# Norm sums in strips, a new order of a mixer's last groups, and turning moved behind the scores

## The diff under test

- The sums of squares go to four strips of 32 partitions, one for each quarter of the tokens, from one added tile instead of two. Variance, reciprocal and root are made on strips of 130 columns, and four more matmuls ("spread") copy the roots to all partitions, inside the next group, ahead of its fourth of eight feature tiles (ahead of the seventh in layer 0's mixer). ScalarE then copies them out of PSUM.
- The last norm adds its last pair of squares on TensorE and works that pair in two halves; the outputs are multiplied by the spread values straight from PSUM.
- In the mixer of layer 0: another order of the steps among its last four input groups, one turning of the sample outputs instead of two, the sample norm inside the last input group, and other places for the DVE and ScalarE work that belongs to them. ScalarE no longer waits for the copied sample rows ahead of the scan, and the last key turning (`rotate(3)`) is behind the first chunk's scores on DVE.
- In the attention the turning of the samples' latent queries is behind the keys and values; buffers are moved to make room.

```diff
         if h == 1:
             plan.step(("ret outer", 0))
             plan.step(("ret outer", 1))
+        if h == 2:
+            plan.step(("ret y", 0))
         if h < RH - 1:
             plan.step(("ret T", h + 1))
             plan.step(("ret S", h + 1))
-    plan.step(("ret y", 0))
+    plan.step(("ret outer", 2))
     hin(8)
+    plan.step("ret norm")
+    plan.step(("ret outer", 3))
+    hin(9)
     plan.step("ssm norm")
-    plan.step("ret norm")
-    plan.step(("ret yT", 0))
-    hin(9)
-    plan.step(("ret outer", 2))
-    plan.step(("ret outer", 3))
+    plan.step(("ret y", 1))
     plan.step("ret spread")
     hin(10)
-    plan.step(("ret y", 1))
+    plan.step("ret yT")
     plan.step("ssm spread")
     hin(11)
-    plan.step(("ret yT", 1))
-    plan.step(("hout", 0), 8)
-    plan.step("ret sample norm")
-    for g in range(1, 4):
+    for g in range(4):
         plan.step(("hout", g), 8)
 
...
     def pe_stats(pe, step, nn):
 
 
-        pe.wait_ge(squares_added, 4 * (nn + 1))
+        terms = [SQS[:]]
+        if nn == NN:
+            terms += [SQT[:, 0, :], SQT[:, 1, :]]
+        b0 = bank0(step)
+        for n, term in enumerate(terms):
+            if n:
+                pe.wait_ge(squares_done, 4 * nn + 3 + n)
+            else:
+                pe.wait_ge(squares_added, 4 * nn + (3 if nn == NN else 4))
+            for q in range(4):
+                mm = nc.tensor.matmul(PS[32 * q:32 * q + 32, b0, TH:TH + TQ], ONES[:, 0:32], term[:, q * TQ:(q + 1) * TQ],
+                                      start=n == 0, stop=n == len(terms) - 1)
+        mm.then_inc(stats_full, 1)
+
+    def pe_spread(pe, step, nn):
+
+        pe.wait_ge(root_done, nn + 1)
         b0 = bank0(step)
         for q in range(4):
-            for j in range(2):
-                mm = nc.tensor.matmul(PS[:, b0 + q, TH:TH + TQ], ONES, SQS[:, j, q * TQ:(q + 1) * TQ],
-                                      start=j == 0, stop=j == 1)
-        mm.then_inc(stats_full, 1)
+            mm = nc.tensor.matmul(PS[:, b0 + q, TH:TH + TQ], ONES[32 * q:32 * q + 1, :], VT[32 * q:32 * q + 1, 2, :],
+                                  start=True, stop=True)
+        mm.then_inc(spread_full, 1)
+
+    def spread_at(pe, at_k, step, nn):
+
+        return lambda k: pe_spread(pe, step, nn) if k == at_k else None
...
-            gemm(pe, (f, "in", 1), 2, KD, x_rhs)
+            gemm(pe, (f, "in", 1), 2, KD, x_rhs, before_k=spread_at(pe, 3, (f, "in", 0), nn))
...
+            if nn == NN and pair == 3:
+                for m in range(2):
+                    act.wait_ge(last_done, m + 1)
+                    nc.scalar.activation(SQT[:, m, :], XT[:, 6 + m, :], ACT.Square).then_inc(squares_done, 1)
+            else:
+                nc.scalar.activation(SQT[:], XT[:, 2 * pair:2 * pair + 2, :], ACT.Square).then_inc(squares_done, 1)
...
-        def stats(nn):
+        def roots(nn):
             act.wait_ge(rcp_done, nn + 1)
-            nc.scalar.activation(RSTD[:], RCP[:], ACT.Sqrt).then_inc(rstd_done, 1)
+            nc.scalar.activation(VT[:, 2, :], VT[:, 1, :], ACT.Sqrt).then_inc(root_done, 1)
+
+        def stats(step, nn):
+            roots(nn)
+            act.wait_ge(spread_full, nn + 1)
+            b0 = bank0(step)
+            nc.scalar.activation(RSTD[:].rearrange("p (q t) -> p q t", q=4), PS[:, b0:b0 + 4, TH:TH + TQ],
+                                 ACT.Copy).then_inc(rstd_done, 1)
...
             dve.wait_ge(stats_full, nn + 1)
-            b0 = bank0(step)
-            link(nc.vector.tensor_scalar(VT[:].rearrange("p (q t) -> p q t", q=4), PS[:, b0:b0 + 4, TH:TH + TQ],
-                                         1.0 / D, EPS, ALU.mult, ALU.add))
-            nc.vector.reciprocal(RCP[:], VT[:]).then_inc(rcp_done, 1)
-            dve.wait_ge(rstd_done, nn + 1)
+            link(nc.vector.tensor_scalar(VT[:, 0, :], PS[:, bank0(step), TH:TH + TQ], 1.0 / D, EPS, ALU.mult, ALU.add))
+            nc.vector.reciprocal(VT[:, 1, :], VT[:, 0, :]).then_inc(rcp_done, 1)
+            if nn == NN:
+                dve.wait_ge(spread_full, nn + 1)
+            else:
+                dve.wait_ge(rstd_done, nn + 1)
...
+            if step == (phases[-1], "out", 3):
+                for m in range(2):
+                    x = halves(XT[:, 2 * pair + m, :])
+                    ins = nc.vector.scalar_tensor_tensor(x, acc(step)[:, 2 * m:2 * m + 2, :], scale, x, ALU.mult, ALU.add)
+                    ins.then_inc(acc_free[plan.set_of[step]] if m else last_done, 1)
+                wait_free(dve, step)
+                dve.sem_inc(last_done, 1)
+                return
...
+            x = XT[:, t, :].rearrange("p (q t) -> p q t", q=4)
+            nc.vector.scalar_tensor_tensor(x, x, PV[:, V_FINAL + t:V_FINAL + t + 1], PS[:, bf:bf + 4, TH:TH + TQ],
+                                           ALU.mult, ALU.mult).then_inc(y_done, 1)
...
+                pool.wait_ge(squares_done, q + 1)
                 if pair == 0:
-                    pool.wait_ge(squares_done, q + 1)
-                    nc.gpsimd.tensor_copy(SQS[:], SQT[:]).then_inc(squares_added, 1)
+                    nc.gpsimd.tensor_tensor(SQS[:], SQT[:, 0, :], SQT[:, 1, :], ALU.add).then_inc(squares_added, 1)
                 else:
-                    pool.wait_ge(squares_done, q + 1)
                     pool.wait_ge(squares_added, q)
-                    nc.gpsimd.tensor_tensor(SQS[:], SQS[:], SQT[:], ALU.add).then_inc(squares_added, 1)
+                    nc.gpsimd.tensor_tensor(SQS[:], SQS[:], SQT[:, 0, :], ALU.add).then_inc(sum_half, 1)
+                    halves_added[0] += 1
+                    pool.wait_ge(sum_half, halves_added[0])
+                    nc.gpsimd.tensor_tensor(SQS[:], SQS[:], SQT[:, 1, :], ALU.add).then_inc(squares_added, 1)
...
+        def ret_sample_norm(k):
+            if k != 6:
+                return
+            wait_free(pe, "ssm spread")
             pe.wait_ge(sqm_done, 1)
             two = SQM[:].rearrange("p (h m) s -> p m h s", m=2)
             for m in range(2):
-                mm = nc.tensor.matmul(PS[:, bank0(step), 0:RH * NS].rearrange("p (h s) -> p h s", h=RH), ONES, two[:, m],
+                mm = nc.tensor.matmul(PS[:, bank0("ssm spread"), 0:RH * NS].rearrange("p (h s) -> p h s", h=RH), ONES, two[:, m],
                                       start=m == 0, stop=m == 1)
-            mm.then_inc(full(step), 1)
+            mm.then_inc(rsn_full, 1)
+
+        ret_sample_outer(2)
+        hin(8)
+        ret_norm()
+        ret_sample_outer(3)
+        hin(9)
+        ssm_norm()
+        ret_sample_out(1)
+        ret_spread()
+        hin(10)
+        ret_sample_turns()
+        ssm_spread()
+        hin(11, before_k=ret_sample_norm)
...
-        act.wait_ge(xr_loaded, 16 * 24)
...
-        a.splits(2)
-        rotate(3)
-        a.splits(2)
-
...
+        a.splits(2)
         chunk_scores(0)
+        a.splits(2)
+        rotate(3)
...
             if i == 1:
                 sample_state(0)
                 sample_state(1)
+            if i == 3:
+                sample_state(2)
...
         rstd_pair(("hin", 8), ZG[:, 0])
-        a.splits(2)
+        step = "ret norm"
+        wait_full(dve, step)
+        nc.vector.tensor_scalar(RV[:], PS[:, bank0(step), :], 1.0 / RDV, EPS, ALU.mult, ALU.add).then_inc(free(step), 1)
+        a.splits(2)
+        sample_state(3)
+        wait_free(dve, step)
+        nc.vector.reciprocal(RV[:], RV[:]).then_inc(rv_done, 1)
+        link(gate_ret(0))
+        a.splits(2)
+        dve.wait_ge(yg_done, 4)
+        rstd_pair(("hin", 9), ZG[:, 1])
         step = "ssm norm"
         wait_full(dve, step)
         nc.vector.tensor_scalar(SV[:], PS[:, bank0(step), 0:TH], 1.0 / 512, EPS, ALU.mult, ALU.add).then_inc(free(step), 1)
+        a.splits(2)
         wait_free(dve, step)
         nc.vector.reciprocal(SV[:], SV[:]).then_inc(sv_done, 1)
-        step = "ret norm"
-        wait_full(dve, step)
-        nc.vector.tensor_scalar(RV[:], PS[:, bank0(step), :], 1.0 / RDV, EPS, ALU.mult, ALU.add).then_inc(free(step), 1)
-        wait_free(dve, step)
-        nc.vector.reciprocal(RV[:], RV[:]).then_inc(rv_done, 1)
-        sample_columns(0)
-        link(gate_ret(0))
-        a.splits(2)
-        dve.wait_ge(yg_done, 4)
-        rstd_pair(("hin", 9), ZG[:, 1])
-        a.splits(2)
-        sample_state(2)
-        sample_state(3)
-        link(gate_ret(1))
...
+        chunk_end(0)
         pool.wait_ge(xr_loaded, 16 * 24)
-        chunk_end(0)
+        pool.dma_start(SSS[:], io["state_ssm"][:, 0:4]).then_inc(sss_loaded, 16)
...
-            if g == 1:
-                latent_turns()
...
+        latent_turns()
         scores(0)
```

More of the change, by code:

```diff
@@ L529, in ffn @@
                 splits(10)
-                wait_free(act, (f, "out", g))
+                if nn + 1 < NN or g < 3:
+                    wait_free(act, (f, "out", g))
                 squares(nn + 1, g)
-                splits(1)
-                highs(nn + 1, g)
```

(181 more changed lines are left out.)

93 lines of the change are left out of this document (44 added, 49 removed).

## The computation

```python
def rms_norm(x, w):
    return x * lax.rsqrt(jnp.mean(x * x, axis=-1, keepdims=True) + 1e-6) * w

def swiglu(h, w_in, w_out):
    gate, up = jnp.split(h @ w_in, 2, axis=-1)
    return (jax.nn.silu(gate) * up) @ w_out

for l in range(2):
    x += 0.5 * swiglu(rms_norm(x, norm_ffn1[l]), ...)
    h = rms_norm(x, norm_mix[l])
    # layer 0: retention (4 heads) and a Mamba-2 scan (16 heads), behind one input and one output
    #   projection; each retention head and each group of the scan is normed and gated by silu
    # layer 1: latent attention of 16 heads; the sample tokens attend over 2048 cached rows
    x += mixer(h)
    x += 0.5 * swiglu(rms_norm(x, norm_ffn2[l]), ...)
y = rms_norm(x, final_norm_w)
```

## The kernel as it stood

| | before |
| --- | --- |
| median of 3 runs | 2392.91 us |
| profiled execution, its own time | 2398.48 us |
| its span in the profile | 2396.7 us |
| TensorE (PE) busy | 2301.7 us, 96% |
| VectorE (DVE) busy | 1174.8 us, 49% |
| ScalarE (ACT) busy | 769.8 us, 32% |
| GpSimd (POOL) busy | 195.7 us, 8% |
| mean granted TensorE clock | 0.984 |

### Its profile

How to read it: one execution, slowest core, us unless ns; L and a number is a source line. 1 busy time by engine, 2 the same in 40 slices (tenths; PEclk the granted TensorE clock), 3 DMA queues, 4 the chain that set the end, 5 groups by cost and what they waited for, 6 DMA issues and landing times.

```text
span 2396.7 us, 49073 instructions
## 1 busy us (share of the span) xinstructions
PE 2301.7 (96%) x19678; PEld 2234.5 (93%) x19678; DVE 1174.8 (49%) x1829; ACT 769.8 (32%) x1325; POOL 195.7 (8%) x232
## 2 busy tenths in 40 slices
PE   8999999889998899999999999999999999999996
PEld 8999999888787899999999999999987799999996
DVE  5444335775445535444335444434757745444334
ACT  4333233432223423332323322333224334223232
POOL 1000001023100000000000000000213510000000
PEclk9999999999999999999999999999999999999998
DMA  4232333232233232233333332333446722332332
GB/s 140 88 92 92 97 102 100 71 97 80 86 109 129 62 98 79 88 92 100 89 106 89 93 98 90 97 100 98 129 162 208 265 95 76 94 95 88 97 101 93
DMA packets 119474, 249.46 MB, mean 104 GB/s; under 512 B 15216, under 2 KB 15360, under 8 KB 118000
## 3 DMA queue, kind: packets, MB, share of 16 engines
q1 hardware_dynamic: 105408, 193.05, 26.8%
q0 software_dynamic: 13792, 54.43, 6.6%
q10 hardware_dynamic: 144, 0.09, 0.0%
HBM read 237.30 MB, written 9.95 MB: 103 GB/s over the span
## 4 chain that ended last, share of the span: by engine, by line
PE 68%; DVE 4%; issue 2%; ACT 1%; POOLq 0%; POOL 0%; DVEq 0%; ACTq 0%
PE psum L353 59%; PE psum L2112 2%; PE psum L2156 1%; DVE w_low L331 1%; PE psum L2148 1%; PE psum L1034 1%; PE psum L2079 1%; PE psum L2053 1%; PE psum L2204 1%; PE psum L1021 1%; PE psum L2099 0%; PE psum L370 0%; DVE ret_sample_state L1609 0%; DVE keys L2415 0%; PE psum L2058 0%
## 5 line engine op out<-in xcount | busy, mean ns | idle before, releaser
L331 DVE TENSOR_TENSOR w_low<-w_raw,w_high 128x512 fp32r<-128x512 f32 x720 | 526.1, 750 | 662.4 <-ACT w_high L325 662.2
L353 PE MATMUL psum<-x_high,w_high 128*128 128x260 f32 x3840 | 779.2, 285 | 46.7 <-DVE w_low L331 19.7
L353 PE MATMUL psum<-x_low,w_high 128*128 128x260 f32 x3840 | 774.9, 283 | 0.0
L353 PE MATMUL psum<-x_high,w_low 128*128 128x260 f32 x3840 | 773.7, 283 | 0.0
L353 PEld LDWEIGHTS psum<-x_high,w_high 128*128 128x128 f32 x3840 | 594.1, 190 | 52.6 <-issue 17.0
L325 ACT ACTIVATE w_high<-w_raw 128x512 fp32r<-128x512 f32 x720 | 434.6, 623 | 514.5 <-PE psum L353 490.3
L353 PEld LDWEIGHTS psum<-x_low,w_high 128*128 128x128 f32 x3840 | 596.4, 190 | 0.0
L353 PEld LDWEIGHTS psum<-x_high,w_low 128*128 128x128 f32 x3840 | 595.4, 190 | 0.0
L353 PE MATMUL psum<-hidden_high,w_low 128*128 128x260 f32 x1408 | 284.0, 283 | 0.0
L353 PE MATMUL psum<-hidden_high,w_high 128*128 128x260 f32 x1408 | 283.1, 282 | 0.0
L353 PE MATMUL psum<-hidden_low,w_high 128*128 128x260 f32 x1408 | 282.9, 282 | 0.0
(11 more groups left out here) (358 smaller groups left out, 1786.0 us busy)
## 6 DMA issues: line engine op xcount, KB each, us to landing
w_raw<-in_weights_dram SPq DMA_DIRECT2D x720, 256.0 KB, 2.7
cache_pages<-in_cache_pages_dram POOLq DMA_DIRECT2D x128, 272.0 KB, 4.3
ret_sample_state<-in_state_ret_dram POOLq DMA_DIRECT2D x2, 2048.0 KB, 8.2
out_ret_s_dram<-ret_sample_state POOLq DMA_DIRECT2D x2, 2048.0 KB, 7.5
residual<-in_x_dram SPq DMA_DIRECT2D x4, 520.0 KB, 6.6
out_y_dram<-residual SPq DMA_DIRECT2D x8, 260.0 KB, 2.2
ssm_sample_state<-in_state_ssm_dram POOLq DMA_DIRECT2D x2, 1024.0 KB, 8.2
out_ssm_s_dram<-ssm_sample_state POOLq DMA_DIRECT2D x2, 1024.0 KB, 5.0
```

Source lines behind the costliest of these rows:

```text
L331: nc.vector.tensor_tensor(WL[:, slot, :], WRAW[:, slot, :], WH[:, slot, :].bitcast(F32), ALU.subtract).then_inc(w_split, 1)
L353: mm = nc.tensor.matmul(PS[:, b0 + 2 * m + half, 0:cols], w, x[:, half * cols:(half + 1) * cols], start=start, stop=stop)
```

## A guess before measuring

TensorE, busy for 96% of the span and carrying the chain of waits, was taken to bound the kernel. Savings of 8, 6, 9, 9 and 2 us sum to 34, 31 kept for new small waits: 2362 us, range 2352 to 2375.

## On the chip

New time over old: 0.9858, so faster.

The kernel takes 2359.68 us as the median of four runs (2358.48 to 2361.99), beside 2393.45 us for the kernel before on the same chip. The ratio is 0.9858, with a 95% interval of 0.9841 to 0.9875: 33.8 us shorter.

A forecast was written before the change was run, and what follows sets the result against it.

The forecast's parts named there:

- the new order of the last groups: Layer 0's mixer, last input groups: reordering shortens TensorE's 13.7 us of waits between 730 and 830 us; 9 us saved.
- The scan's start: Layer 0's mixer: dropping ScalarE's sample-row wait and turning the last key behind the scores removes TensorE's 9.4 us wait; 9 us saved.
- The end: After the last matmul: halves past GpSimd and strips cut the 13.6 us chain to 5.5 to 6; 8 us saved.
- The norm sums in the stages: Six other norm sums, about 2 us each: strips plus spread take 1 us a stage; 6 us saved.
- The attention's 2 us: Attention: turning the latent queries behind the values frees about 2 us that TensorE waits for the keys.
- The whole norm part: Last norm's chain and the six other norm sums together: 8 us and 6 us saved.

## Afterwards

### Why the total was right and two of its terms were not

The forecast was 2362 us, range 2352 to 2375; 2359.68 us was measured. The total came out by luck: two large errors cancelled.

**The main cause of the gain is the new order of the last groups in layer 0's mixer.** Alone it makes the kernel 19.5 us shorter (2373.53 us, ratio 0.9916) of 33.8 us in all. The prediction gave it 9 us. It saw the right waits, 13.7 us of them between 730 and 830 us, but expected a third to move elsewhere, and they did not: 1.8 us are left there. And it priced a wait by its own length. Behind the waits three groups of 96 matmuls had taken 14.22, 13.28 and 13.29 us, with a granted clock of 0.81, 0.87 and 0.87, and without the waits such a group takes 11.74 us at 1.00: another 5.6 us. TensorE's idle time from group 8 to the next norm sums fell by 13.7 us (19.4 to 5.7), its busy time by 6.6. Two other traces with the old order have the same three slow groups within 0.04 us. Two runs that put a wait of known length back into the kernel after show the surcharge close behind it: 2.3 us of waiting cost 3.7 us up to the start of group 10, and 5.2 us cost 6.8. Over the whole mixer stage they cost only 0.9 and 3.6 us, because other parts of it, with the same instructions, came shorter in those executions; and their totals (2363.37 and 2365.45 us, on a chip where the kernel before took 2395.87) do not settle what a wait costs in the end. The engine had stood still for 4.6, 1.9 and 3.2 us ahead of the three slow groups; of its two clock levels, 2.4 and 1.2 GHz, it was then granted the lower for a part of each. The Trainium skill, "TensorE: Matmul & The Clock Gate", Part 1, says that the array runs at one of just these two levels and falls back to the lower one when it has been idle; the trace agrees, with a granted clock of 0.50 in the last norm sums behind 5.0 us of idle time, 1.00 in a group without a wait, and 1.5 to 2.5 us lost in each of the three slow groups.

**The scan's start gave nothing, where 9 us were forecast.** This is the step that failed: that removing ScalarE's wait for the sample rows, and so TensorE's wait of 9.4 us, would give its length. With this part alone the kernel takes 2392.55 us, ratio 0.9999. TensorE's wait is gone, but the last key turning, moved behind the scores, then runs on VectorE while GpSimd multiplies, and takes 14.1 us instead of 5.6. It stands ahead of the scan's weights, so these begin at 546.57 us, hardly sooner than before (547.38). TensorE waits 4.0 us for them and 3.2 us more for other results. Its busy time there grows by 2.1 us, for behind the new waits it is granted the lower clock: the 32 matmuls that use the weights take 3.71 us instead of 1.92, and 16 of the next step 3.78 instead of 2.05. That is 9.3 us for the 9.4. With GpSimd held back until the turning was done, the turning took 5.6 us again and the two VectorE products behind it, which then ran beside GpSimd's, took 2.92 and 4.62 us instead of 1.22: in these rows VectorE is slow wherever GpSimd's products are. The Trainium skill, "SBUF — State Buffer", section "Who interferes with whom", says that a VectorE instruction with two inputs in SBUF blocks against a GpSimd instruction that reads SBUF, because the second input comes through the interface that they share. The trace agrees: the slowed instructions have both inputs there, and the one on record for 9.21 us ended 0.56 us behind GpSimd's last product. The run with GpSimd held back did not make the kernel faster by its median (2360.39 against 2359.68 us). So the slowing is shown, but no run got the 9 us back, and how much of them a better place for the turning or for GpSimd's work would give is open.

**The end was right.** Forecast 8 us; 9.0 us in the trace with the norm part alone (from the sixth sums to the end 390.4 to 381.4 us), some 0.7 of them by the sixth sums themselves. The chain from the residual to the outputs, estimated at 5.5 to 6 us, went from 13.65 to 4.84 us.

**The norm sums in the stages were right in kind and too high by a third.** Forecast 1 us a stage, measured 0.7 (380.04 to 379.34). The busy time did fall by 1.0 us (1.95 to 0.43 + 0.51); where the remaining 0.3 us went is open. No spread had to wait for its root in the stages; the only one that did is the last, 1.8 us. The whole norm part takes the kernel to 2383.11 us, 9.9 us less (7 to 15), with 14 forecast; its trace adds up to 12.5.

**The attention's 2 us can't be confirmed.** TensorE's wait for the keys fell from 2.3 to 0.6 us, but a wait of 1.5 us for the values appeared. Its stage has 322.43 us after, and the same instructions took 320.79 us in another execution; with the old order of the attention it took 325.70 us in one trace and 322.44 in another.

The three parts that ran alone add up to 9.9 + 19.5 + 0.4 = 29.8 us, of 33.8. The other 4 us can be the attention's part, what the parts do together, or chance: the 13 runs of the kernel before on one chip spread over 6.6 us (2391.25 to 2397.88), and each ratio is known to about 4 us. They were not told apart.

### What to carry to other kernels

A wait of the bottleneck engine can be worth more than its length, if its clock falls behind it: look at how long the same group of matmuls takes behind the wait and elsewhere in the trace, and add the difference. Before a wait is priced as a gain, look at what the released work will run beside, above all at what GpSimd does at that time while VectorE waits. Run the parts of a large change one by one even when the total fits: here one term of 9 us was worth nothing and another twice its price.

### What the runs showed that was not expected

- One VectorE addition of 520 columns was on record for 9.21 us instead of 0.70 beside three GpSimd instructions (two products and a copy), although it began 1.6 us ahead of the first of them (534.07 against 535.65 us), while GpSimd was still issuing copies. So it was held through several of GpSimd's instructions, and not by one that had begun before it.
- What a wait adds to the group behind it did not go with its length: 1.5 us behind 2.3 us of waiting and 1.8 behind 5.2 where a wait was put back; 2.5, 1.5 and 1.6 behind 4.6, 1.9 and 3.2 in the kernel before, and nothing behind 1.3 (11.73 us).
- The same instructions with the same waits can be granted another clock: the last 48 us of the mixer stage had 0.96 in one execution and 1.00 in another, 1.5 us apart.
- Executions with the same instructions differ by 2.7 us in the part of the mixer ahead of group 8 and by up to 3.3 in the attention (325.70 to 322.44), so one trace against another can't settle 2 us there.
